# Sixteen modulation chunks and three weight splits change engines in a two-block layer kernel

### What is the reference?

```
sh, sc, gt = jnp.split((s_lat @ w_mod[i] + b_mod[i])[:, None, :], 3, axis=-1)   # the modulation
h = _rms(x, norm_g[i]) * (1.0 + sc) + sh
...
a, b, g = jnp.split(h @ w_in, 3, axis=-1)                                       # _conv_mixer
y = a * jax.nn.sigmoid(b)
y = lax.conv_general_dilated(y, dw[:, None, :], window_strides=(1,), ...) + db  # 31 taps, each channel by itself
y = jax.nn.silu(_layernorm(y, ln_g, ln_b)) * jax.nn.silu(g)
return y @ w_out
...
x = x + gt * o
```

### Which lines change?

Groups 6 to 9 leave TensorE's `mod_step` and become the first two accumulations of VectorE's `late`, four chunk steps in each pair of the convolution (at taps 6, 8, 10 and 13). Their chunks are loaded by GpSimd's queue between the copies for the taps. The low parts of tiles 5, 7 and 9 leave VectorE: ScalarE writes the negated rounded copy of the tile into `w_lo`, and a DMA that adds, issued by GpSimd after the eighth of the pair's sixteen copies, puts the raw tile on top. The chunks that TensorE still reads (groups 4 and 5) use four slots of `gs_sb`; two of the tap matrices move to the place of `sq`.

```diff
-LATE_GROUP = 10
+LATE_GROUP = 6
+DMA_LOW = (N_CONV + 5, N_CONV + 7, N_CONV + 9)
+LATE_IN = ((6, 8, 10, 13),) * 4
-EARLY_RING = 5
+EARLY_RING = 4
...
         def split_done(engine, n):
-            engine.wait_ge(w_lo_done, n + 1)
+            if n in DMA_LOW:
+                engine.wait_ge(w_hi_done, n + 1)
+                engine.wait_ge(lo_added, 16 * (DMA_LOW.index(n) + 1))
+            else:
+                engine.wait_ge(w_lo_done, n + 1 - len([i for i in DMA_LOW if i < n]))
...
-                for s, g in SPREAD_ORDER:
+                for i, (s, g) in enumerate(SPREAD_ORDER):
+                    if i == 8 and j:
+                        n = N_CONV + 2 * j + 3
+                        pool.wait_ge(w_negated, j)
+                        pool.dma_start(w_lo[:, n % 2].bitcast(F32), w_raw[:, n % 2], accum_op=ALU.add).then_inc(lo_added, 16)
                     t = FIRST_PE_TAP + s
                     pool.dma_start(spread[...], ypad[...]).then_inc(y_spread, 16)
...
+            pool.wait_ge(mods_ready, FIRST_GROUPS)
+            load_late(CHUNK_RING)
             for j in range(4):
                 spread_y(j)
-            for c in range(N_EARLY, N_CHUNKS):
...
+                load_late(len(LATE_IN[j]) if j < 3 else N_LATE - late_loaded[0])
...
-            LATE_AT = {(N_POOL + 2, 1): (mod_turn, 6), (N_POOL + 5, 1): (late_sum, 1), (N_POOL + 7, 3): (late_sum, 2)}
+            LATE_AT = {(N_CONV + 6, 0): (late_sum, 0), (N_CONV + 11, 1): (late_sum, 1), (N_CONV_OUT, 2): (mod_turn, 5),
+                       (N_POOL + 2, 1): (mod_turn, 6), (N_POOL + 5, 1): (late_sum, 3), (N_POOL + 7, 3): (late_sum, 4)}
...
                 if j:
                     first_taps(j)
+                    nc.scalar.activation(w_lo[:, (n + 1) % 2], w_raw[:, (n + 1) % 2], ACT.Copy, scale=-1.0).then_inc(w_negated, 1)
...
                 if k == 3:
                     gate(3)
+                    copy_set(5)
+            take_set(5)
             update_steps(N_CONV_OUT, 2)
...
                 for t in range(t0, t1):
-                    if t in LOW_AT:
+                    if t in LOW_AT and N_CONV + 2 * j + LOW_AT[t] not in DMA_LOW:
                         split(n, n % 2)
+                    late(LATE_IN[j].count(t))
```

More of the change, by code:

```diff
@@ L81, in plan @@
 def plan():
-    items = [("pick_h",), ("sk", 0), ("own_h",), ("sv", 0), ("late_sum", 3), ("sq", 0), ("late_turn", 8), ("split", 2), ("sq", 1), ("br", 0), ("scores", 0), ("late", 2)]
+    items = [("pick_h",), ("sk", 0), ("own_h",), ("sv", 0), ("late_sum", 5), ("sq", 0), ("late_turn", 8), ("split", 2), ("sq", 1), ("br", 0), ("scores", 0), ("late", 2)]
     fill = [("br", 1), ("br", 2), ("br", 3), ("rg", 0), ("rg", 1), ("rg", 2)]
@@ L86, in plan @@
         items += [("split", 2 * g + 3), ("late", 2), ("sk", g + 1), ("late", 2), ("after", g), fill[2 * g], ("attend", g)]
-        items += [("split", 2 * g + 4), ("late", 2), ("sv", g + 1), fill[2 * g + 1], ("late_sum", 4 + g), ("scores", g + 1), ("late_turn", 9 + g)]
+        items += [("split", 2 * g + 4), ("late", 2), ("sv", g + 1), fill[2 * g + 1], ("late_sum", 6 + g), ("scores", g + 1), ("late_turn", 9 + g)]
         items += [("late", 2)] if g < 2 else []
@@ L306, in build_program @@
         mod_chunk = place("mod_chunk", v, CHUNK_RING * 2 * MOD_G, F32)[:, :].rearrange("p (s k c) -> p s k c", s=CHUNK_RING, k=2)
-        early_chunk = [mod_chunk[:, i] for i in range(CHUNK_RING)]
-        early_chunk += [place(f"early_chunk_{i}", var + (92 + 4 * i) * K, 2 * MOD_G, F32)[:, :].rearrange("p (k c) -> p k c", k=2)
-                        for i in range(EARLY_RING - CHUNK_RING)]
         csil = blocks(place("csil", v + 12 * K, KB * PAD_W, F32), PAD_W)
@@ L321, in build_program @@
         first_chunk = [t[:, :].rearrange("p (s k c) -> p s k c", s=4, k=2) for t in (y_flat, gs_flat)]
+        early_chunk = [first_chunk[1][:, i] for i in range(EARLY_RING)]
         sa = blocks(place("sa", v1 + 32 * K, 2048, F32), T)
@@ L330, in build_program @@
         assert quad_at[-1] + 512 * QUADS <= v
-        quad_at += [v + 16 * K, v + 18 * K, v1 + 48 * K + 4 * (N_OWN_CONST + TB * OWN + 8)]
+        quad_at += [v1 + 40 * K, v1 + 42 * K, v1 + 48 * K + 4 * (N_OWN_CONST + TB * OWN + 8)]
         quad = [place(f"quad_{k}", o, 128 * QUADS, F32)[:, :].rearrange("p (i g c) -> p i g c", i=QUADS, g=4) for k, o in enumerate(quad_at)]
@@ L417, in build_program @@
         late_in = [sem(f"late_chunk_loaded_{i}") for i in range(CHUNK_RING)]
+        w_negated, lo_added = sem("w_negated"), sem("w_lo_added")
         w_hi_done, w_lo_done = sem("w_hi_done"), sem("w_lo_done")
@@ L586, in load_chunk @@
                 slot = (c - N_FIRST) % EARLY_RING
[L587 to L591, removed]
+                sp.wait_ge(mod_read, c - EARLY_RING + 1)
                 sp.dma_start(early_chunk[slot], mod_stream[c // MOD_CHUNKS, c % MOD_CHUNKS]).then_inc(chunk_in[slot], 16)
@@ L613, in _ @@
             for k in range(KB):
+                if k == 5:
+                    pool.wait_ge(sq_used, KB)
                 dw = c_stage[:, C_QDW + 4 * QUADS * k:C_QDW + 4 * QUADS * (k + 1)].rearrange("p (i g) -> p i g", g=4)
@@ L626, in spread_y, with load_late @@
                     pool.wait_ge(pe_taps_done, 2 * j)
-                for s, g in SPREAD_ORDER:
+                for i, (s, g) in enumerate(SPREAD_ORDER):
[3 more added lines that the diff above has]
+                        pool.dma_start(w_lo[:, n % 2].bitcast(F32), w_raw[:, n % 2], accum_op=ALU.add).then_inc(lo_added, 16)
                     t = FIRST_PE_TAP + s
                     pool.dma_start(spread[32 * s:32 * s + 32, :, g, :], ypad[32 * g:32 * g + 32, :, t:t + SPREAD_W]).then_inc(y_spread, 16)
+            late_loaded = [0]
+            def load_late(n):
+                for l in range(late_loaded[0], late_loaded[0] + n):
+                    c, slot = N_EARLY + l, (N_EARLY + l - N_FIRST) % CHUNK_RING
+                    if l >= CHUNK_RING:
+                        pool.wait_ge(late_step, l - CHUNK_RING + 1)
+                    pool.dma_start(mod_chunk[:, slot], mod_stream[c // MOD_CHUNKS, c % MOD_CHUNKS]).then_inc(late_in[slot], 16)
+                late_loaded[0] += n
+            pool.wait_ge(mods_ready, FIRST_GROUPS)
+            load_late(CHUNK_RING)
             for j in range(4):
                 spread_y(j)
-            for c in range(N_EARLY, N_CHUNKS):
[L635 to L641, removed]
+                load_late(len(LATE_IN[j]) if j < 3 else N_LATE - late_loaded[0])
         @block.tensor
@@ L848, in mod_quarter @@
                 c, i = mod_at
-                if i == set_of(LATE_GROUP):
+                if c == N_EARLY and i == set_of(LATE_GROUP):
                     return
@@ L959, in _ @@
             for j in range(2, 5):
-                tile_lows_last(N_CONV + 2 * j, mod_quarter)
-                tile_lows_last(N_CONV + 2 * j + 1, mod_quarter, amid=(lambda: conv_taps(3)) if j == 4 else None)
+                tile_lows_last(N_CONV + 2 * j, late_quarters(N_CONV + 2 * j, mod_quarter))
+                tile_lows_last(N_CONV + 2 * j + 1, late_quarters(N_CONV + 2 * j + 1, mod_quarter), amid=(lambda: conv_taps(3)) if j == 4 else None)
                 if j < 4:
@@ L974, in _ @@
             tile_lows_last(N_CONV + 10, conv_stat_third)
-            tile(N_CONV + 11, 1, h_hi, h_lo)
+            tile(N_CONV + 11, 1, h_hi, h_lo, quarter=late_quarters(N_CONV + 11))
             update_tiles(N_CONV_OUT, 1, 2, src_hi=g_hi, src_lo=g_lo, ready=h_block(1))
             split_ready(N_POOL)
-            tile_by_halves(2, N_POOL, 0, lambda: late_sum(0), (None, tile_done))
+            tile_by_halves(2, N_POOL, 0, lambda: late_sum(2), (None, tile_done))
             for i in range(1, 8):
@@ L1322, in squares @@
                     if u == 1:
-                        act.wait_ge(mod_read, N_EARLY)
+                        act.wait_ge(pe_taps_done, KB)
                 elif u == 0 and k >= SQ_RING:
@@ L1477, in _ @@
                 nc.scalar.activation(sa[:, 2:4, :], ps[:, (n + 1) % 2], ACT.Sigmoid).then_inc(sig_ready, 1)
-                if j in (1, 3):
-                    copy_set(4 + j // 2)
+                if j == 1:
+                    copy_set(4)
                 if j == 0:
@@ L1483, in _ @@
                 split(n + 3, (n + 1) % 2)
-                if j in (1, 3):
-                    take_set(4 + j // 2)
+                if j == 1:
+                    take_set(4)
                 if j:
                     first_taps(j)
+                    nc.scalar.activation(w_lo[:, (n + 1) % 2], w_raw[:, (n + 1) % 2], ACT.Copy, scale=-1.0).then_inc(w_negated, 1)
             def gate(j):
@@ L1777, in late @@
                     chunk = mod_chunk[:, i % CHUNK_RING].rearrange("p k c -> p (k c)")
-                    vec = csil[:, kb, PAD_C:PAD_C + 1] if p == 0 else c2_silu[:, kb:kb + 1]
+                    vec = csil[:, kb, PAD_C:PAD_C + 1] if LATE_GROUP + 2 * p < N_MOD_GROUPS // 2 else c2_silu[:, kb:kb + 1]
```

### Where does the old version spend its time?

How to read it: one execution, slowest core, us unless ns; L and a number is a source line. 1 busy time by engine, 2 the same in 40 slices (tenths; PEclk the granted TensorE clock), 3 DMA queues, 4 the chain that set the end, 5 groups by cost and what they waited for, 6 DMA issues and landing times.

```text
span 806.7 us, 11688 instructions; the slowest of 8 cores (801.0 to 806.7 us)
## 1 busy us (share of the span) xinstructions
PE 774.7 (96%) x4968; PEld 582.7 (72%) x4968; DVE 442.5 (55%) x614; ACT 241.9 (30%) x332; POOL 73.0 (9%) x135
## 2 busy tenths in 40 slices
PE   3999999999999999999999999999999999999995
PEld 1576465665778888787899778898887787665653
DVE  2448595958687789956688555636245230221001
ACT  3425122132671543423335231314241012212101
POOL 4004041240001000110010001101000000000000
PEclk9999999999999999999999999999999999999998
DMA  9979885836127434584382999997779897999994
GB/s 254 333 225 279 282 232 209 261 91 208 52 87 236 149 107 155 196 273 157 128 284 72 321 335 290 291 300 250 232 243 317 285 325 253 316 338 337 341 315 155
DMA packets 36387, 191.82 MB, mean 238 GB/s; under 512 B 4720, under 2 KB 4976, under 8 KB 21104
## 3 DMA queue, kind: packets, MB, share of 16 engines
q1 hardware_dynamic: 24768, 151.82, 57.7%
q0 software_dynamic: 11136, 37.95, 15.2%
q10 hardware_dynamic: 432, 1.31, 0.5%
HBM read 182.21 MB, written 0.26 MB: 226 GB/s over the span
## 4 chain that ended last, share of the span: by engine, by line
PE 80%; DMA 8%; DVE 6%; ACT 3%; issue 2%; POOL 1%; SPq 0%; DVEq 0%; ACTq 0%
PE ps L1048 14%; PE ps L690 13%; PE ps L647 9%; PE ps L649 8%; PE ps L648 8%; PE ps L699 7%; DMA w_raw<-w_stream 5%; PE at_ps L929 3%; DMA spread<-ypad 2%; PE at_ps L787 2%; PE at_ps L1208 2%; PE at_ps L754 1%; ACT w_hi L1311 1%; PE at_ps L1140 1%; POOL spread L629 1%
## 5 line engine op out<-in xcount | busy, mean ns | idle before, releaser
L647 PE MATMUL ps<-h_hi,w_hi 128*128 128x512 f32 (+1 forms) x304 | 113.9, 375 | 2.7 <-DVE h_lo L1845 1.7
L649 PE MATMUL ps<-h_hi,w_lo 128*128 128x512 f32 (+1 forms) x304 | 110.1, 362 | 0.0
L648 PE MATMUL ps<-h_lo,w_hi 128*128 128x512 f32 (+1 forms) x304 | 109.9, 362 | 0.0
L690 PE MATMUL ps<-h_hi,w_hi 128*128 128x512 f32 x240 | 95.9, 400 | 0.0
L690 PE MATMUL ps<-h_lo,w_hi 128*128 128x512 f32 x240 | 93.7, 390 | 0.0
L1048 PE MATMUL ps<-w_raw,h_own 128*64 128x256 f32 x736 | 84.1, 382 | 0.8 <-DVE h_own L2118 0.8
L1924 DVE SCALAR_TENSOR_TENSOR y_sb<-ypad,cols,y_sb 128x512 f32<-128x512 f32 x112 | 75.2, 746 | 0.4 <-ACT y_sb L1457 0.4
L1713 DVE TENSOR_TENSOR w_lo<-w_raw,w_hi 128x2048 fp32r<-128x2048 f32 x28 | 64.0, 2287 | 20.7 <-ACT w_hi L1311 20.7
L1048 PEld LDWEIGHTS ps<-w_raw,h_own 128*64 128x64 f32 x736 | 51.0, 137 | 28.7 <-issue 3.0
L647 PEld LDWEIGHTS ps<-h_hi,w_hi 128*128 128x128 f32 x304 | 57.3, 188 | 16.2 <-issue 5.4
L1789 DVE SCALAR_TENSOR_TENSOR mod_acc<-mod_chunk,c_silu,mod_acc 128x1024 f32<-128x1024 f32 x42 | 53.8, 1282 | 25.0 <-DMA mod_chunk<-mod_stream 23.2
(11 more groups left out here) (272 smaller groups left out, 1214.8 us busy)
## 6 DMA issues: line engine op xcount, KB each, us to landing
w_raw<-w_stream SPq DMA_DIRECT2D x119, 1024.0 KB, 11.2
mod_chunk<-mod_stream POOLq DMA_DIRECT2D x56, 512.0 KB, 6.8
spread<-ypad POOLq DMA_DIRECT2D x64, 131.0 KB, 7.0
mod_chunk<-mod_stream SPq DMA_DIRECT2D x15, 512.0 KB, 8.3
early_chunk<-mod_stream SPq DMA_DIRECT2D x9, 512.0 KB, 9.2
y_sb<-mod_stream SPq DMA_DIRECT2D x8, 512.0 KB, 11.5
gs_sb<-mod_stream SPq DMA_DIRECT2D x8, 512.0 KB, 15.5
w_raw<-w_stream SPq DMA_DIRECT2D x6, 512.0 KB, 17.0
```

Source lines behind the costliest of these rows:

```text
L647: nc.tensor.matmul(out_ap, a_hi, b_hi, start=start, stop=False, skip_group_check=True)
L648: nc.tensor.matmul(out_ap, a_hi, b_lo, start=False, stop=False, skip_group_check=True)
L649: last = nc.tensor.matmul(out_ap, a_lo, b_hi, start=False, stop=stop, skip_group_check=True)
L690: nc.tensor.matmul(ps[:, bank, m, :], w_hi[:, slot, k, c], part[:, k, :], start=k == 0 and part is src_hi, stop=False, skip_group_check=True)
```

### How fast was the old version?

| what | value |
|---|---|
| time, median of 3 (range) | 809.24 us (808.93 to 810.21) |
| the profiled execution: its own time, span of its slowest core | 808.45 us, 806.7 us |
| busy in the span: TensorE, VectorE, ScalarE, GpSimd | 774.7, 442.5, 241.9, 73.0 us |
| chain that ended last: TensorE, DMA, VectorE, ScalarE | 80%, 8%, 6%, 3% |
| granted TensorE clock, median of the cores of each die | 0.994, 0.997 |

### Faster or slower?

Faster: a run takes 1.1% less time than it did.

| what | before | after |
|---|---|---|
| time, median of 3 and of 4 runs | 809.24 us (809.73 with the fourth run, of 889.41, in it) | 801.82 us (799.39 to 802.86) |
| ratio after to before, 95% interval | | 0.989 (0.987 to 0.991) |
| profiled execution: its own time, span of the slowest core | 808.45, 806.7 us | 802.85, 801.0 us |
| spans of the eight cores | 801.0 to 806.7 us | 789.0 to 801.0 us |
| busy: TensorE, VectorE, ScalarE, GpSimd (slowest core) | 774.7, 442.5, 241.9, 73.0 us | 765.6, 454.2, 247.9, 85.1 us |

The kernel became some 8 us faster: 7.4 us by the medians (809.24 to 801.82), 8.9 us by the mean span of the eight cores (804.3 to 795.4).

The account below looks back on a forecast made before the run. TensorE was taken to bind the convolution between 65 and 200 us. Chunks less returning sums gave -8.0 us, plus 1.5 of waiting and 1.0 for the DMA: -5.5 us, so 803.7 us, 8 times in 10 between 799.5 and 809.5.

Parts of the forecast that it names:

- TensorE binds, sixteen chunks leave it: Convolution, 65 to 200 us: TensorE is the limit; sixteen chunks of groups 6 to 9 leave it, 0.57 us each, 9.1 us.
- Two sums over VectorE's new accumulator come back for 1.1 us: On TensorE: two sums over the new accumulator, each shaped like a chunk, add 1.1 us, leaving -8.0 us.
- VectorE just about ties, 1.5 us of waiting: Convolution pairs: VectorE's 29.2 to 30 us meet TensorE's 30.5; pair 3, 30.4 against 30.0; 1.5 us waiting before column sums.
- feared course: Adding DMA lands in 16 us, TensorE waits 5 us before three tiles' lows, VectorE waits for late chunks: 813 us; slower: 0.17.
- The adding DMA lands too late now and then, 1 us: Low parts of three tiles: about 11 us free for a 1 MB transfer taking 11.2 us from HBM; 1 us for all.
- Everything behind the convolution shifts with it: After the convolution: everything moves along with the convolution's change; no size of its own.

### Why the prediction came out right, and which of its terms did not

The forecast was 803.7 us, within 799.5 to 809.5; the kernel took 801.8 us against 809.2. The main cause of the gain: TensorE, which bound the convolution before, lost sixteen modulation chunks of products of about 0.75 us each, and VectorE could take them at nearly their full worth because three low parts of weight tiles, 2.29 us each, left it. The stretch from the first tap to the column sums went from 107.9 to 95.8 us on six of eight cores. Each half alone gave little: with only the chunks moved the ratio to before was 0.997 (0.993 to 1.001), with only the low parts moved 1.000 (0.997 to 1.003), with both 0.989 (0.987 to 0.991). With both moved, and products of the chunks' shape put back on TensorE, it was 1.000 (0.996 to 1.005).

- **TensorE binds, sixteen chunks leave it.** Right in the mechanism, and mis-sized: this is the step that failed. The forecast took 0.57 us a chunk from its row in the chain of waits, 9.1 us in all. Two tiles with eight chunks took 28.14 us and without them 22.01 us, 0.77 us a chunk, 12.3 us for sixteen; products of that shape put back, unread, cost 0.73 us each. A row of the chain gives the time between its own start and the next; the products next to each chunk were longer as well (2.95 us for twelve, against 2.72 to 2.81).
- **Two sums over VectorE's new accumulator come back for 1.1 us.** Not measured by itself. One stands in the convolution's stretch; behind the column sums, where the other and a turn of the modulation now stand, the kernel lost 1.6 us.
- **VectorE just about ties, 1.5 us of waiting.** The tie was right: on core 0 it was 28.7 to 28.9 us busy in stretches of 29.0 to 29.8. The charge was not needed: TensorE waited 0.7 us at the column sums on one core and not at all on the others. On that core VectorE had waited 6.9 us for loads of its new chunks, a wait that the forecast named only in its feared course. How near the edge is shows the kernel with the low parts back on VectorE: 1.5 to 5.5 us of waiting at the column sums on all eight cores, and two thirds of the gain gone between the first tap and the first product of the core's own tokens.
- **The adding DMA lands too late now and then, 1 us.** It did not: 1 MB landed in 8.1 to 9.6 us where 10.5 to 12.2 us were free on the two cores read, and no product with a low part waited. The 11.2 us, taken from loads of weights, was too high here, but it is no bound: in the kernel with only the low parts moved two of the three transfers took 12.4 to 14.0 us on every core. That kernel had 16.2 us free for the first two (core 0), since its tiles still held the chunks, and did not wait either. Why they took longer there is open. The feared course, 16 us and 813 us, did not come.
- **Everything behind the convolution shifts with it.** Right for the second part, which took 348.2 us before and 348.3 after; the 1.6 us above were lost ahead of it.
- **Not in the sum: the start.** The forecast had TensorE binding from 65 us on, but on core 0 of the kernel before the chain of waits reached the first taps through the shifted copies of pair 0 that they read (16.7 us of copies, up to 91.8 us). In the changed kernel two cores waited 2.0 and 2.9 us for these copies (1.2 us at most before). Their next 32 tap products took 5.34 us against 3.64 us elsewhere, and the granted clock was 0.83 there from 90 to 100 us. One of them was the slowest core, so the metric fell by less than the convolution did. This came again when the changed kernel was profiled once more (1.9 and 2.3 us, again on two cores). The first taps came 1.1 us later on the mean of the cores in the first profile, but not in the second (90.1 us, against 90.2 before): that part is not shown to be the change's.

Two misses pointed the same way, to a larger gain: 3.2 us too little for the chunks, and 2.5 us charged for waits that did not come. What the start, the two cores' slow taps and the stretch behind the column sums took back hid a part of it. So it is partly luck that the net of 5.5 us lies only 1.9 us short of the measured 7.4.

On the clock: TensorE sat idle ahead of each slow stretch, for 1.9 to 3.0 us at the taps of pair 0, and for 5.5 us in the kernel with the low parts back on VectorE, where 0.66 was granted from 190 to 200 us. A mean of 0.66 or 0.83 is a stretch of which a part ran at 1.2 GHz and the rest at 2.4: in that last kernel products came 0.42 to 0.43 us apart behind the wait and 0.23 us apart from 197.6 us on. The Trainium skill, "TensorE: Matmul & The Clock Gate", section "What's actually happening", says that the throttled clock is the default and that activity releases it; the traces agree, with 5.34 us for products behind a wait that took 3.64 us elsewhere, and 1.00 again under the work that followed. Not every such wait had this price: on one core of the kernel with the products put back, 2.75 us of idling were followed by 3.64 us at a granted 1.00.

What stays open is why the copies of pair 0 land late on some cores. With lighter late chunks the waits were smaller in both traces taken (at most 1.6 and 0.5 us), yet one core of the kernel with only the low parts moved, which loads none of them so early, also waited 2.3 us, and no core of the kernel with only the chunks moved, which loads all of them, waited over 1.1 us.

### What carries over to other kernels?

Price a small operation that is strewn into a stream of products by the length of the stream with and without it, not by its own row. When work moves from the binding engine to one that waits, add up the receiver's busy time a period against the shortened period: if they meet, something else has to leave the receiver. Here that second move was worth nothing without the first. Where cores run the same program, compare the same event on all of them, and in a second profile, before explaining the slowest one.

### What did the runs show of the hardware that was not expected?

- A DMA that adds 1 MB within the on-chip memory landed in 8.1 to 9.6 us (median 8.4 on the slowest core) beside a DMA share of about 0.9, less than the 11.6 us of a 1 MB weight tile in the same trace. Its issue took GpSimd 1.0 us, against 0.53 us for a copy of 131 KB. In the kernel with only the low parts moved, two of the three took 12.4 to 14.0 us on each of the eight cores, still without a wait of TensorE at the products that read them.
- Eight products of 32 columns set between products of 128 columns cost some 0.2 us beyond the 0.57 us of their own row.
- A short wait of TensorE can cost more than its length: 2.0 us of idling was followed by 1.7 us of lost speed (5.34 against 3.64 us). It need not: 2.75 us of idling in another kernel was followed by products at full speed (3.64 us).
